# Whole diagonals in the last tile, earlier stores of the kept blocks, and x of the first tile loaded by itself

### What does this kernel compute?

```python
u = expert_u[experts]
act = gelu(einsum('td,tkd->tk', h_t, u))
vv = expert_v[experts]
return einsum('tk,tkd->td', gates * act, vv)
...
return rms_norm(h, norm_final_gain)
```

### Which lines change?

In the first stage x of tile 0 is a transfer of its own, x of tile 1 comes after the gain and the constants, and ScalarE runs one root on a constant before it waits for x. In the front stage the output weights are loaded first, and SyncE issues the stores of z and of the kept blocks in its loop over the weight loads. In the last tile each pick is multiplied alone, with a diagonal of 128x128 on the whole array, summed in one pair of banks that starts with the residual; the final norm squares these banks directly, the final gain is made at pick 100 and copied at pick 104, and the output is stored in two halves. Declarations of the new semaphores and of the memory of the whole diagonals (the same memory, 4 of 128 columns in place of 8 of 64) are left out below.

```diff
@@ -214,10 +214,10 @@
         with nc.Block() as block:
             @block.sync
             def _(sp):
-                sp.dma_start(x_all[:, 0:2 * DM].rearrange("p (t d) -> p t d", t=2),
-                             a["x"][0:2 * P, :].rearrange("(t p) d -> p t d", p=P)).then_inc(x_first_in, 16)
+                sp.dma_start(x_all[:, 0:DM], a["x"][0:P, :]).then_inc(x_first_in, 16)
                 sp.dma_start(gain_mix, a["gain_mix"].partition_broadcast(P)).then_inc(const_in, 16)
                 sp.dma_start(kept, a["constants"][:, 0:N_KEPT]).then_inc(const_in, 16)
+                sp.dma_start(x_all[:, DM:2 * DM], a["x"][P:2 * P, :]).then_inc(x_second_in, 16)
                 sp.dma_start(wz, a["wz"]).then_inc(wz_in, 16)
                 sp.dma_start(wab, a["wab"]).then_inc(wz_in, 16)
                 sp.dma_start(x_all[:, 2 * DM:].rearrange("p (t d) -> p t d", t=TILES - 2),
...
@@ -259,8 +259,11 @@
                     A.activation(z_all[:, ds(t * HALF, HALF)], bank[2], ACT.Copy)
                     A.activation(ab_all[:, ds(t * 8, 8)], bank[3][:, 0:8], ACT.Copy).then_inc(z_kept, 1)
 
+                act.wait_ge(eps_set, 1)
+                A.activation(stat[:, 31:32], eps_col, ACT.Sqrt)
                 act.wait_ge(x_first_in, 16)
                 root_mean(0)
+                act.wait_ge(x_second_in, 16)
                 root_mean(1)
                 keep(0, 0)
                 act.wait_ge(x_in, 16)
...
@@ -379,16 +382,7 @@
                     first = FS + n * PW
                     sp.dma_start(hn_tiles[n, :, :].rearrange("p (d s) -> p d s", d=DB),
                                  hn_t.rearrange("p (d s) -> p d s", d=DB)[:, :, first:first + PW]).then_inc(hn_stored, 16)
-                for u in range(4, UNITS):
-
-                    sp.wait_ge(proj_made, u - 3)
-                    sp.dma_start(wc[u % 4], a["wc"][(u + 4) % UNITS, :, :]).then_inc(wc_in[u % 4], 16)
-                sp.dma_start(w_out, a["w_out"]).then_inc(w_out_in, 16)
-                sp.wait_ge(z_silu, 4)
-                for b in range(2):
-                    sp.dma_start(z_tiles[:, b, :, :].rearrange("t p k -> p t k"),
-                                 z_all.rearrange("p (t k) -> p t k", t=TILES)[:, :, b * 2 * P:(b + 1) * 2 * P]).then_inc(z_stored, 16)
-                for u in range(12):
+                def store_kept(u):
 
                     if u < 8:
                         sp.wait_ge(normed, u + 1)
...
@@ -397,6 +391,21 @@
                     b, h = u % 4 // 2, u % 2
                     sp.dma_start(kept_tiles[u // 4, 1:FRONT, b, :, h * P:(h + 1) * P].rearrange("t p k -> p t k"),
                                  qkv_t[:, u * FS + P:(u + 1) * FS].rearrange("p (t k) -> p t k", t=FRONT - 1)).then_inc(qkv_stored, 16)
+
+                sp.dma_start(w_out, a["w_out"]).then_inc(w_out_in, 16)
+                for u in range(4, UNITS):
+
+                    sp.wait_ge(proj_made, u - 3)
+                    sp.dma_start(wc[u % 4], a["wc"][(u + 4) % UNITS, :, :]).then_inc(wc_in[u % 4], 16)
+                    if u in (9, 10):
+                        sp.wait_ge(z_silu, 4)
+                        b = u - 9
+                        sp.dma_start(z_tiles[:, b, :, :].rearrange("t p k -> p t k"),
+                                     z_all.rearrange("p (t k) -> p t k", t=TILES)[:, :, b * 2 * P:(b + 1) * 2 * P]).then_inc(z_stored, 16)
+                    if u >= 8:
+                        store_kept(u - 8)
+                for u in range(8, 12):
+                    store_kept(u)
                 sp.wait_ge(z_stored, 16 * 2)
 
             @block.tensor
...
@@ -843,8 +855,11 @@
                         sp.wait_ge(D["state_made"], nth(3, 1, 2))
                         sp.dma_start(idle_place, a["wc"][4, :, :]).then_inc(U["weights_in"], 16)
                 store(TILES - 2)
-                store(TILES - 1)
-                sp.wait_ge(X["out_stored"], 16 * TILES)
+                sp.wait_ge(first_half, 1)
+                sp.dma_start(out[SEQ - P:, 0:HALF], hf_tile[(TILES - 1) % 2][:, 0:HALF]).then_inc(X["out_stored"], 16)
+                sp.wait_ge(X["out_made"], TILES)
+                sp.dma_start(out[SEQ - P:, HALF:], hf_tile[(TILES - 1) % 2][:, HALF:]).then_inc(X["out_stored"], 16)
+                sp.wait_ge(X["out_stored"], 16 * (TILES + 1))
 
             @block.scalar
             def _(act):
...
@@ -1015,8 +1030,12 @@
                     j, k = q % PICKS // TOPK, q % TOPK
                     if k == 0:
                         act.wait_ge(X["gates_scaled"], q // TOPK + 1)
-                    act.wait_ge(X["used"], USED0 + q + 1 - DIAGS)
-                    A.activation(diag[k % DIAGS], pair_ident, ACT.Copy, scale=gates[:, ds(j * TOPK + k, 1)]).then_inc(X["weights_made"], 1)
+                    if q < (TILES - 1) * PICKS:
+                        act.wait_ge(X["used"], USED0 + q + 1 - DIAGS)
+                        A.activation(diag[k % DIAGS], pair_ident, ACT.Copy, scale=gates[:, ds(j * TOPK + k, 1)]).then_inc(X["weights_made"], 1)
+                    else:
+                        act.wait_ge(X["used"], USED0 + max(q + 1 - DIAGS // 2, (TILES - 1) * PICKS - DIAGS + 2 * (q % 4) + 2))
+                        A.activation(whole_diag[k % (DIAGS // 2)], ident, ACT.Copy, scale=gates[:, ds(j * TOPK + k, 1)]).then_inc(X["weights_made"], 1)
 
                 def pick(t, j, k):
                     n = t * PICKS + j * TOPK + (k + 1)
...
@@ -1024,7 +1043,8 @@
                     A.activation(scored_gelu[:, k:k + 1], dots[:, k:k + 1], ACT.Gelu).then_inc(X["gelu_made"], 1)
                     act.wait_ge(X["gelu_made"], n)
                     act.wait_ge(X["weights_made"], n)
-                    A.activation(diag[k % DIAGS], diag[k % DIAGS], ACT.Copy, scale=scored_gelu[:, k:k + 1]).then_inc(X["diag_made"], 1)
+                    of = diag[k % DIAGS] if t < TILES - 1 else whole_diag[k % (DIAGS // 2)]
+                    A.activation(of, of, ACT.Copy, scale=scored_gelu[:, k:k + 1]).then_inc(X["diag_made"], 1)
                     if n + 1 < TILES * PICKS:
                         gated_identity(n + 1)
 
...
@@ -1064,13 +1084,22 @@
                                 next_root(t + 1)
                             if q == TURNED:
                                 turned(t + 1)
-                        if q == PICKS - 1:
+                        if q == PICKS - 1 and not last:
                             cross(t)
+                        if last and q == 104:
+                            act.wait_ge(X["fin_gain"], TILES)
+                            act.wait_ge(X["scored"], TILES * PHEADS)
+                            A.activation(hf_t[:, 0:HALF], bank[0], ACT.Copy)
+                            A.activation(hf_t[:, HALF:], bank[1], ACT.Copy).then_inc(last_gain, 1)
                         if t > 0 and q == 3:
                             final_sum(t - 1)
                         if t > 0 and q == 7:
                             final_root(t - 1)
-                final_sum(TILES - 1)
+                act.wait_ge(X["used"], USED0 + TILES * PICKS)
+                for half in range(2):
+                    cols = slice(half * HALF, (half + 1) * HALF)
+                    m = A.activation(h_now[:, cols], low_sum[half], ACT.Square, accum_out=(f_stat[:, 0:1], last_sum)[half])
+                m.then_inc(X["f_sumsq"], 1)
                 final_root(TILES - 1)
 
             @block.vector
...
@@ -1289,10 +1318,16 @@
                 def final_out(t):
                     dve.wait_ge(X["f_root"], t + 1)
                     vc.link(V.reciprocal(f_stat[:, 3:4], f_stat[:, 2:3]))
-                    dve.wait_ge(X["fin_gain"], t + 1)
+                    if t < TILES - 1:
+                        dve.wait_ge(X["fin_gain"], t + 1)
+                    else:
+                        dve.wait_ge(last_gain, 1)
                     for half in range(2):
                         cols = slice(half * HALF, (half + 1) * HALF)
-                        m = V.scalar_tensor_tensor(hf_tile[t % 2][:, cols], hf_tile[t % 2][:, cols], f_stat[:, 3:4], bank[half], ALU.mult, ALU.mult)
+                        of = hf_tile[t % 2][:, cols] if t < TILES - 1 else low_sum[half]
+                        m = V.scalar_tensor_tensor(hf_tile[t % 2][:, cols], of, f_stat[:, 3:4], bank[half] if t < TILES - 1 else hf_t[:, cols], ALU.mult, ALU.mult)
+                        if t == TILES - 1 and half == 0:
+                            m.then_inc(first_half, 1)
                     m.then_inc(X["out_made"], 1)
 
                 def unit(w, k):
...
@@ -1398,7 +1433,8 @@
                         unit(n - FIRST_WINDOW, k)
                         if k == 11 and n + 1 < TILES * PHEADS:
                             gate(n + 1, (j + 1) % PHEADS)
-                take_sum(TILES - 1)
+                dve.wait_ge(X["f_sumsq"], TILES)
+                vc.link(V.tensor_tensor(f_stat[:, 0:1], f_stat[:, 0:1], last_sum, ALU.add))
                 final_mean(TILES - 1)
```

(31 more changed lines are left out.)

### Where does the old version spend its time?

One profiled execution on the slowest core, in us unless ns is written; L12 is line 12 of the kernel. 1 busy time (PEld: TensorE's weight loads), 2 busy tenths in 40 slices (PEclk: granted clock), 3 DMA queues, 4 the chain that ended last, 5 costly groups with the idle time before them and its releaser, 6 DMA issues.

```text
span 3037.5 us, 39425 instructions
## 1 busy us (share of the span) xinstructions
PE 2261.7 (74%) x13068; PEld 1068.0 (35%) x13068; DVE 2186.5 (72%) x5446; ACT 1447.1 (48%) x4171; POOL 1250.4 (41%) x1168
## 2 busy tenths in 40 slices
PE   8988778767886788767786778867786677665655
PEld 4446344224432344324442344323331333221211
DVE  1464777668877878678877877778876777676664
ACT  3532454445665555435655555444453444443333
POOL 0000444443444445444444444544544444544443
PEclk9999899888998899989998989998898888888887
DMA  3251999999999999999999999999999999999997
GB/s 124 80 187 54 384 419 417 420 396 411 399 420 421 418 415 412 419 420 407 399 418 420 418 407 403 419 420 405 413 420 421 406 402 408 403 418 421 421 421 321
DMA packets 192169, 1154.64 MB, mean 380 GB/s; under 512 B 20704, under 2 KB 47968, under 8 KB 60384
## 3 DMA queue, kind: packets, MB, share of 16 engines
q0 software_dynamic: 147456, 1073.81, 85.5%
q1 hardware_dynamic: 30048, 56.32, 5.2%
q10 hardware_dynamic: 14464, 22.02, 2.0%
HBM read 1136.35 MB, written 15.73 MB: 379 GB/s over the span
## 4 chain that ended last, share of the span: by engine, by line
DMA 41%; PE 25%; DVE 12%; ACT 6%; issue 5%; POOL 4%; SPq 0%; POOLq 0%; DVEq 0%; ACTq 0%
DMA ring_mem<-in_experts,work 40%; PE bank L1678 13%; DVE ring_mem L1378 6%; POOL ring_mem L747 4%; PE bank L1625 3%; PE bank L1410 3%; PE bank L1579 2%; ACT work L1027 1%; DMA work<-in_x 1%; ACT work L1024 1%; ACT L919 1%; DMA kept_tiles<-ring_mem 1%; ACT L1024 1%; PE bank L1679 1%; DVE ring_mem L1306 1%
## 5 line engine op out<-in xcount | busy, mean ns | idle before, releaser
L747 POOL DMA_INDIRECT ring_mem<-in_experts,work x1024 | 1189.8, 1162 | 1459.9 <-PE bank L1679 1281.2
L1378 DVE CUSTOM_DVE_ANT_0 ring_mem<-ring_mem,work 128x1024 f32<-128x1024 f32 x1024 | 1251.4, 1222 | 532.6 <-DMA ring_mem<-in_experts,work 517.8
L1678 PE MATMUL bank<-ring_mem,work 64*64 64x512 f32 x4096 | 1190.2, 704 | 494.4 <-ACT work L1027 487.0
L1679 PE MATMUL bank<-ring_mem,work 64*64 64x512 f32 x4096 | 1190.3, 704 | 0.0
L1024 ACT ACTIVATE work<-work 128x1 f32<-128x1 f32 x1024 | 206.2, 201 | 1238.2 <-DVE work L1378 1179.0
L1678 PEld LDWEIGHTS bank<-ring_mem,work 64*64 64x64 f32 x4096 | 290.9, 150 | 1127.4 <-ACT work L1027 709.9
L1027 ACT ACTIVATE work<-work 128x64 f32<-128x64 f32 x1024 | 357.1, 349 | 33.7 <-issue 0.2
L1019 ACT ACTIVATE work<-kept,work 128x64 f32<-128x64 f32 x1024 | 341.0, 333 | 11.0 <-issue 11.0
L1679 PEld LDWEIGHTS bank<-ring_mem,work 64*64 64x64 f32 x4096 | 291.0, 150 | 0.0
L1410 PE MATMUL bank<-work 128*128 128x128 f32 x1080 | 189.6, 315 | 130.6 <-ACT work L864 58.0
L1410 PEld LDWEIGHTS bank<-work 128*128 128x128 f32 x1080 | 156.4, 214 | 259.6 <-issue 79.4
(11 more groups left out here) (290 smaller groups left out, 2296.5 us busy)
## 6 DMA issues: line engine op xcount, KB each, us to landing
ring_mem<-in_experts,work POOLq DMA_INDIRECT x1024
work<-in_wc ACTq DMA_DIRECT2D x31, 512.0 KB
ring_mem<-in_w_query SPq DMA_DIRECT2D x16, 576.0 KB, 8.1
late<-in_wc SPq DMA_DIRECT2D x16, 512.0 KB, 3.5
work<-kept_tiles SPq DMA_DIRECT2D x42, 128.0 KB
x_all<-in_w_out SPq DMA_DIRECT2D x1, 4096.0 KB, 14.2
work<-in_x SPq DMA_DIRECT2D x8, 512.0 KB, 11.7
out<-work SPq DMA_DIRECT2D x8, 512.0 KB
```

The lines of the kernel that those rows point to most:

```text
L747: G.indirect_dma_start(ring[k % RING], None, a["experts"], bass.IndirectOffsetOnAxis(ap=pick_now[:, k:k + 1], axis=0)).then_inc(got[k % RI ...
L1378: V.tensor_tensor_reduce(out=row, in0=row, in1=hf_tile[t % 2], scale=1.0, scalar=0.0, op0=ALU.mult, op1=ALU.add, accum_out=dots[:, k:k + 1 ...
L1678: PE.matmul(low_sum[half][high if odd else low], of[low], row[low], start=(q == 1 and odd == 1), stop=(q == PICKS - 1))
L1679: m = PE.matmul(high_sum[half][low if odd else high], of[high], row[high], start=(q == 1 and odd == 1), stop=(q == PICKS - 1))
```

### What were the times without the change?

| what | before |
|---|---|
| time, median of 3 | 3042.99 us |
| profiled execution, its own time | 3039.46 us |
| its span | 3037.5 us |
| TensorE products (PE), busy | 2261.7 us (74%) |
| VectorE (DVE), busy | 2186.5 us (72%) |
| ScalarE (ACT), busy | 1447.1 us (48%) |
| gathers of expert rows: share of the 16 DMA engines | 85.5% of the span |
| moved over the whole span | 1154.64 MB, mean 380 GB/s |
| DMA rate from 2680 to 3000 us | 418 to 422 GB/s |
| granted TensorE clock, 2680 to 2780 us / 2940 to 3000 us | 0.83 / 0.77 |

### Faster or slower?

New time over old: 0.996, so close to no change.

The change took the kernel from 3042.99 us to 3030.43 us (medians of 11 runs each; 3024.48 to 3035.54 after). The ratio is 0.996, with a 95% interval from 0.9951 to 0.9968: 9.7 to 14.9 us of 3042.99 us. The profiled execution after has a span of 3029.4 us, against 3037.5 us before; a single pair of executions differs by more or less than the medians do, so the two traces are compared stage by stage.

What follows compares the result with a forecast made beforehand. Between first and last gather the DMA of expert rows was taken as the bound, about 2.5 us a pick. The terms -2.6 - 6 - 3.7 + 1 = -11.3 us gave about 3031 us, range 3025 to 3039.

Steps and rivals of the forecast that it cites:

- faster by over 0.3%: Whole kernel: the outcome held likeliest, at 0.63, against 0.30 for within 0.3% and 0.07 for slower.
- Front stage: End of the front stage: SyncE's twelve late stores, issued among the weight loads, stop delaying the next stage; about -6 us.
- the stores fit into SyncE's idle time: Front stage: weight loads come every 7 us, leaving SyncE idle time for the stores; part of the -6 us.
- unit weights behind the 4 MB of output weights: Front stage: output weights, now ahead in the queue, should land before the fifth unit needs its own; no size given.
- Opening: Before the first root: half the bytes bring x about 1.4 us sooner, the table load leaves the path; about -2.6 us.
- Last tile: Behind the last product: crossing, adding and their wait go, 11.4 us become about 7.7 us; -3.7 us.
- a lag of TensorE: End of the last tile: each pick takes four full TensorE passes, 3.4 us at the lower clock; 1 us taken back.
- The gain ahead of the gathers reaches the end undiminished: First to last gather: bound by DMA of expert rows, so time gained ahead should reach the end in full.
- The strongest way to the other side: Last tile: TensorE, half at the lower clock, lags 0.9 us a pick; 64 picks cost 59 us, about 3090 us; called unlikely.

### Why was the prediction right, and which step missed?

The time was right: 3031 us was forecast, 3030.43 us measured, and the kernel is faster by over 0.3%, as was held likeliest (ratio 0.9951 to 0.9968). But two of the three parts of its sum were mis-sized. That the errors cancel is luck.

**The main cause** of the gain is the wait for SyncE at the end of the front stage, with the shorter end behind the last dot product second. Before, VectorE, the last of the other engines, had ended at 204.5 us and SyncE issued stores until 210.4 us; with the change VectorE's idle time there fell from 6.60 to 0.46 us. With this part of the change alone the kernel's ratio is 0.9974 (0.9963 to 0.9985).

- *Front stage, forecast -6 us: right in size* (6.14 us of idle time gone). That the stores fit into SyncE's idle time was right too: eight of the twelve are issued among the loads and four right behind them, and the last is out at 195.6 us. TensorE didn't wait for unit weights behind the 4 MB of output weights, as was forecast: its one wait in that stage is 1.09 us at the start. But the stores' new place isn't needed: with only the 4 MB of output weights moved ahead of the loads, and the stores left behind the loop, the idle time is 0.46 us as well and the ratio 0.9975 (0.9962 to 0.9988). With the stores among the loads and the weights loaded last, behind all of them, it is 0.9975 (0.9963 to 0.9986). What made SyncE late was that it issued the stores at the stage's end just behind the 4 MB, which the DMA moved at 393 GB/s; it is enough that the weights don't go just ahead of the stores.
- *Opening (x of tile 0 loaded alone, the root's table loaded ahead), forecast -2.6 us: this step failed.* It priced x and the table load, and took it that what follows tile 0's norm follows it at once. The first transposes did come 2.58 us sooner in the profiled pair (x 1.82 us and the root's table load 1.28 us, less a new wait of VectorE for the constants), and about 2 us sooner (8.23 us) than in four other profiled kernels with the old opening (10.20 to 10.42 us). Then TensorE waited 3.36 us for the z weights, and tile 2's norm for the rest of x, which ScalarE gets no sooner (20.97 us before, 21.18 us after). The pair shows 0.9 us of gain at the stage's last products (86.49 and 85.57 us), but the four other kernels with the old opening start them at 85.29 to 85.69 us: nothing is shown to be left. With this part alone the kernel's ratio is 0.9999 (0.9987 to 1.0012). With TensorE's wait for the z weights moved back as well, the second tile's transposes gained 1.65 us more and the third tile's nothing.
- *Last tile (each pick multiplied alone, no crossed halves), forecast -3.7 us and +1 us for a lag of TensorE: too small.* From the first ScalarE instruction behind the last product to the end of the span it took 11.4 us before and 6.9 us after, where 7.7 us was forecast. There is no lag: four passes take 1.98 us, a pick comes each 2.5 us, and TensorE idles 0.5 us between picks at the full clock. So the profiled pair shows -4.4 us (15.33 to 10.91 us behind the last dot product's start), and the mean of all profiles -5.5 us (16.33 us over six kernels with the old end, 10.88 us over two with the new one). In four of the six, products of the old end ran at the lower clock in the last pair of picks, which the one profile of before didn't show. With this part alone the kernel's ratio is 0.998 (0.9967 to 0.9994).
- *The gain ahead of the gathers reaches the end undiminished: not contradicted.* The gathers took 2714.20 us before and 2716.05 us after, and between 2709.5 and 2721.1 us in the others. The timed ratios of the three parts multiply to 0.9974 x 0.998 x 0.9999 = 0.9953, inside the whole's interval from 0.9951 to 0.9968.
- *The strongest way to the other side, TensorE at the lower clock for half of the last tile,* didn't come: the granted clock from 2700 to 3000 us was 0.98, against 0.82 before.

With the opening at nothing the sum is -6.1 - 4.4 = -10.5 us by the profiled pair, and -6.1 - 5.5 = -11.6 us by the mean of all ends, against 12.6 us between the medians (9.7 to 14.9 us). A stretch at the lower clock late in the first stage is left out of it (the last products take 8.80 us after and 7.11 us before), because it comes with either opening, in four of five profiles with the old one and in two of three with the new one.

Three small slips changed nothing: the terms give 3031.7 us, 64 picks at 0.9 us make 58 us and not 59 us, and before, ScalarE had ended the front stage at 200.8 us already; only VectorE worked until 204.5 us.

On the table load, the Trainium skill (ScalarE: Activation LUTs, "What ACT_TABLE_LOAD costs") gives about 1283 ns for the load and about 1380 ns of drain for each switch. The trace agrees on the load (1.28 us) and shows no drain on top of it: at the kernel's end the load starts 0.02 us behind the square's last record and the root 0.02 us behind the load. The measurement decides, so a load taken off the path is worth 1.3 us here: in the opening the root starts 2.73 us behind the square's start before, and 1.45 us after.

### What carries over to other kernels?

When an engine that only issues transfers is the last into a barrier, look for the large load that was put ahead of its small stores before moving the stores about: one line that loads the 4 MB earlier was worth as much here as the whole rearrangement of the loads and stores (ratios 0.9975 and 0.9974). A gain at the head of a kernel counts only up to the next landing, so follow the path to the second and third tile and ask what each waits for before pricing it. A one-off end (the last tile) may use twice the array time where the gathers set the pace, if that takes steps off the path behind the last gather; and the price of such an end is better taken from several executions than from one.

### What did the runs show of the hardware?

Whole diagonals take four passes a pick where pairs took two, at no cost that these runs show: the last tile took 321.86 and 320.06 us with them, and 319.39 to 321.41 us without. TensorE was busy 253.79 us of the 300 us from 2700 us on, with a granted clock of 0.98, against 181.38 us at 0.82. Before, it idled 1.2 to 3 us ahead of each late pair, and the spacing of its products changed between 0.43 and 0.85 us; after, it mostly idles 0.5 us a pick, at 0.43 us. The Trainium skill (TensorE: Matmul & The Clock Gate, "HAM oscillation — how this bites in real kernels") tells of the same pattern, short groups of products with waits for data between them and a clock that falls in the waits. The trace agrees in kind, with the two clocks above, though some falls come within a pair (before, from 0.48 to 0.84 us in the pair at 2859 us).

How long SyncE takes to issue one and the same transfer depended on what was issued ahead of it. A kept block's store took 0.36 to 0.61 us (median 0.43) when issued among the loads, 0.64 to 5.71 us (median 0.78) behind the 4 MB of output weights, and 0.64 to 3.28 us (median 0.66) at the same place with these weights loaded earlier. The z stores took 8.11 us for two behind these weights, and 1.06 us with the weights loaded earlier.
